# Long convolution: the next job's unfold ahead of this job's sums, forward transforms one job ahead

### What is the reference?

```
def long_conv(z, h_freq):
    L = z.shape[1]
    zf = jnp.fft.rfft(z.astype(jnp.float32), n=2 * L, axis=1)
    return jnp.fft.irfft(zf * h_freq, n=2 * L, axis=1)[:, :L].astype(z.dtype)

def hyena_branch(p_hy, sc_w, sc_b, flt, flt_bias):
    ...
    z = v
    for o, gate in enumerate((x1, x2)):
        z = gate * (long_conv(z, h_freq[:, o]) + flt_bias[o] * z)
    return z
```

### What does the change do?

The unfold becomes a function of its own. It writes into the buffer `y` of the job, and the joined values of a latent job go to a new buffer `z` in place of `level`. VectorE's order becomes: products of a job, gate of the job before, unfold of the next job, sums of the job. An unfold stays behind the sums where its forward needs the gate of two jobs earlier (`late`), which is so for the second order of the second layer. TensorE makes the forward of the next job behind the inverse of the job before, and the units of the latents are dealt out anew: some ahead of the next forward, most behind it, none behind the last inverse. Within `products` the two pairs of multiplications change places, and so do two of the operations in `sums`.

```diff
     if l < DEPTH - 1:
-        units = [(i, *part) for i in (*kv, *q) for part in (x, c)]
-        upon_forward = {0: [0], 1: [1], 2: [2], 3: [3], 4: [4], 5: [5], 6: [6], 7: [7]}
-        upon_inverse = {6: [8], 7: [9]}
+        steps = [((), ((kv0, x), (kv0, c))), ((), ((kv1, x), (kv1, c))), ((), ((0, c),)), ((), ((1, c),)),
+                 ((), ((0, x), (2, c))), ((), ((1, x),)), ((), ()), ((), ((2, x),))]
     else:
-        units = [(i, *part) for i in kv for part in (x, c)] + [(i, *x) for i in q]
-        upon_forward = {0: [0], 1: [1], 2: [3], 3: [5]}
-        upon_inverse = {0: [2], 1: [4], 2: [6]}
-    return units, upon_forward, upon_inverse
+        steps = [((), ((kv0, x), (kv1, x))), (((kv0, c),), ((0, x),)), (((kv1, c),), ((1, x),)), ((), ((2, x),))]
...
+    late = [o == 1 and order0[t, half] == i - 2 for i, (t, _, _, o, half) in enumerate(jobs)]
...
         @block.tensor
...
+            forward(0)
             for i in range(NJ):
-                forward(i)
-                latents(upon_forward.get(i, ()))
                 if i >= 1:
                     inverse(i - 1)
-                    latents(upon_inverse.get(i - 1, ()))
+                latents(ahead_of[i])
+                if i + 1 < NJ:
+                    forward(i + 1)
+                latents(behind[i])
             inverse(NJ - 1)
-            latents(upon_inverse.get(NJ - 1, ()))
...
-            def products(i):
+            def unfold(i):
...
-                    nc.vector.tensor_tensor(s["level"][:, 0].rearrange("p (i k) n -> p i k n", i=2), *by_slot, ALU.add)
-                    nc.vector.tensor_tensor(s["level"][:, 1].rearrange("p (k i) n -> p i k n", i=2), *by_slot, ALU.subtract).then_inc(s["z_done"], 1)
+                    nc.vector.tensor_tensor(level[:, 0].rearrange("p (i k) n -> p i k n", i=2), *by_slot, ALU.add)
+                    nc.vector.tensor_tensor(level[:, 1].rearrange("p (k i) n -> p i k n", i=2), *by_slot, ALU.subtract).then_inc(s["z_done"], 1)
...
+            def products(i):
...
-                nc.vector.tensor_tensor(u[:, :, :, 0], z[:, :, :, 0], h[:, :, :, 1], ALU.mult)
-                nc.vector.tensor_tensor(u[:, :, :, 1], z[:, :, :, 1], h[:, :, :, 0], ALU.mult).then_inc(s["u_done"], 1)
                 for c in range(2):
                     last = nc.vector.tensor_tensor(w[:, :, :, c], z[:, :, :, c], h[:, :, :, c], ALU.mult)
                 last.then_inc(s["products_done"], 1)
+                for c in range(2):
+                    last = nc.vector.tensor_tensor(u[:, :, :, c], z[:, :, :, c], h[:, :, :, 1 - c], ALU.mult)
+                last.then_inc(s["u_done"], 1)
...
+            unfold(0)
             for i in range(NJ):
                 products(i)
                 if i >= 1:
                     gate(i - 1)
+                if i + 1 < NJ and not late[i + 1]:
+                    unfold(i + 1)
                 sums(i)
+                if i + 1 < NJ and late[i + 1]:
+                    unfold(i + 1)
             gate(NJ - 1)
```

More of the change, by code:

```diff
@@ L14 @@
+import itertools
 import math
@@ L1133, in latent_units @@
 def latent_units(l):
-    kv, q = range(QC, QC + KVC), range(QC)
     x, c = spans(True)
+    kv0, kv1 = QC, QC + 1
     if l < DEPTH - 1:
-        units = [(i, *part) for i in (*kv, *q) for part in (x, c)]
-        upon_forward = {0: [0], 1: [1], 2: [2], 3: [3], 4: [4], 5: [5], 6: [6], 7: [7]}
-        upon_inverse = {6: [8], 7: [9]}
-    else:
-        units = [(i, *part) for i in kv for part in (x, c)] + [(i, *x) for i in q]
-        upon_forward = {0: [0], 1: [1], 2: [3], 3: [5]}
-        upon_inverse = {0: [2], 1: [4], 2: [6]}
-    return units, upon_forward, upon_inverse
+        steps = [((), ((kv0, x), (kv0, c))), ((), ((kv1, x), (kv1, c))), ((), ((0, c),)), ((), ((1, c),)),
+                 ((), ((0, x), (2, c))), ((), ((1, x),)), ((), ()), ((), ((2, x),))]
+    else:
+        steps = [((), ((kv0, x), (kv1, x))), (((kv0, c),), ((0, x),)), (((kv1, c),), ((1, x),)), ((), ((2, x),))]
+    units = [(i, *part) for step in steps for of in step for i, part in of]
+    ends = list(itertools.accumulate(len(of) for step in steps for of in step))
+    ranges = [range(first, past) for first, past in zip([0, *ends], ends)]
+    return units, ranges[0::2], ranges[1::2]
 def latent_loads(sp, l, w_in, latent, k):
@@ L1168, in conv_stage @@
             "latent_done", "raw_done"]
-    units, upon_forward, upon_inverse = latent_units(l)
+    late = [o == 1 and order0[t, half] == i - 2 for i, (t, _, _, o, half) in enumerate(jobs)]
+    units, ahead_of, behind = latent_units(l)
     own = [name for t, _, _ in streams for name in (f"dft{t}", f"h{t}", f"idft{t}") if name not in early]
@@ L1172, in conv_stage @@
     chunks = XT // 2
-    bufs += [("other", [P, chunks, 2 * HALF]), ("level", [P, 2, 4, HALF]), ("t", [P, 2, chunks, 2, HALF]),
+    bufs += [("other", [P, chunks, 2 * HALF]), ("z", [P, 2, chunks, 2, HALF]), ("t", [P, 2, chunks, 2, HALF]),
              ("u", [P, 2, chunks, 2, HALF]), ("y", [P, 2, 2, chunks, 2, HALF])]
@@ L1186, in _ @@
                 sp.wait_ge(s["products_done"], order0[t, 1] + 1)
+                sp.wait_ge(s["u_done"], order0[t, 1] + 1)
                 conv_load(sp, data, f"h{t}", l, 1, consts, dram)
@@ L1282, in raws, with other @@
                     nc.scalar.activation(raw[:, at:at + size], m.ps[:, 6 + n % 2, 0:size], ACT.Copy).then_inc(s["raw_done"], 1)
-            for i, (t, at, n, o, half) in enumerate(jobs):
-                J = n // P // 2
+            def other(i):
+                J = jobs[i][2] // P // 2
                 act.wait_ge(s["fwd_done"], i + 1)
@@ L1290, in _ @@
                 nc.scalar.activation(s["other"][:, 0:J], m.ps[:, 1:2 * J:2], ACT.Copy).then_inc(s["other_done"], 1)
[L1291 to L1294, removed]
+            other(0)
+            for i in range(NJ):
+                raws(ahead_of[i])
+                if i + 1 < NJ:
+                    other(i + 1)
+                raws(behind[i])
         @block.vector
@@ L1310, in products @@
                     dve.wait_ge(s["inv_done"], i - 1)
-                first, other = m.ps[:, 0:2 * J:2], s["other"][:, 0:J]
+                first, other, y = m.ps[:, 0:2 * J:2], s["other"][:, 0:J], s["y"][:, i % 2, :, 0:J]
                 if t == 0:
+                    level = y.rearrange("p s x c n -> p s (x c) n")
                     by_slot = [x.rearrange("p i (k n) -> p i k n", k=2) for x in (first, other)]
-                    nc.vector.tensor_tensor(s["level"][:, 0].rearrange("p (i k) n -> p i k n", i=2), *by_slot, ALU.add)
-                    nc.vector.tensor_tensor(s["level"][:, 1].rearrange("p (k i) n -> p i k n", i=2), *by_slot, ALU.subtract).then_inc(s["z_done"], 1)
-                    dve.wait_ge(s["z_done"], i + 1)
-                    halves = s["level"][:, :, 0:2], s["level"][:, :, 2:4]
+                    nc.vector.tensor_tensor(level[:, 0].rearrange("p (i k) n -> p i k n", i=2), *by_slot, ALU.add)
+                    nc.vector.tensor_tensor(level[:, 1].rearrange("p (k i) n -> p i k n", i=2), *by_slot, ALU.subtract).then_inc(s["z_done"], 1)
+                else:
+                    nc.vector.tensor_tensor(y[:, 0].rearrange("p j c n -> p j (c n)"), first, other, ALU.add)
+                    nc.vector.tensor_tensor(y[:, 1].rearrange("p j c n -> p j (c n)"), first, other, ALU.subtract).then_inc(s["z_done"], 1)
+            def products(i):
+                t, at, n, o, half = jobs[i]
+                J = n // P // 2
+                w, u, y = s["t"][:, :, 0:J], s["u"][:, :, 0:J], s["y"][:, i % 2, :, 0:J]
+                transfer, loaded = data[f"h{t}"]
+                h = transfer[:, :, :, :, half * HALF:(half + 1) * HALF]
+                dve.wait_ge(s["z_done"], i + 1)
+                if t == 0:
+                    z, level = s["z"][:], y.rearrange("p s x c n -> p s (x c) n")
+                    halves = level[:, :, 0:2], level[:, :, 2:4]
                     nc.vector.tensor_tensor(z[:, 0], *halves, ALU.add)
@@ L1321, in products @@
                 else:
-                    nc.vector.tensor_tensor(z[:, 0].rearrange("p j c n -> p j (c n)"), first, other, ALU.add)
-                    nc.vector.tensor_tensor(z[:, 1].rearrange("p j c n -> p j (c n)"), first, other, ALU.subtract).then_inc(s["z_done"], 1)
-                    dve.wait_ge(s["z_done"], i + 1)
+                    z = y
                 dve.wait_ge(loaded, 16 * (o + 1))
-                nc.vector.tensor_tensor(u[:, :, :, 0], z[:, :, :, 0], h[:, :, :, 1], ALU.mult)
-                nc.vector.tensor_tensor(u[:, :, :, 1], z[:, :, :, 1], h[:, :, :, 0], ALU.mult).then_inc(s["u_done"], 1)
                 for c in range(2):
@@ L1336, in sums @@
                 w, u, y = s["t"][:, :, 0:J], s["u"][:, :, 0:J], s["y"][:, i % 2, :, 0:J]
+                dve.wait_ge(s["products_done"], i + 1)
                 dve.wait_ge(s["u_done"], i + 1)
-                dve.wait_ge(s["products_done"], i + 1)
```

(9 more changed lines are left out.)

### Where does the old version spend its time?

One profiled execution on the slowest core, in us unless ns is written; L12 is line 12 of the kernel. 1 busy time (PEld: TensorE's weight loads), 2 busy tenths in 40 slices (PEclk: granted clock), 3 DMA queues, 4 the chain that ended last, 5 costly groups with the idle time before them and its releaser, 6 DMA issues. The chain is left out here.

```text
span 2796.5 us, 34389 instructions
## 1 busy us (share of the span) xinstructions
PE 2463.9 (88%) x12666; PEld 1514.5 (54%) x12666; DVE 1020.7 (36%) x1897; ACT 614.0 (22%) x1225; POOL 644.5 (23%) x600
## 2 busy tenths in 40 slices
PE   7997988899999996998888779889999869988886
PEld 2444656555555444555554457645687445555553
DVE  5454469345321235221111165934432341211113
ACT  4342210145111111221111132014310112211121
POOL 0002200166321001222221123026532022222221
PEclk9998999899999996999999989989999879999998
DMA  9872120102123507999999923012034389999995
GB/s 356 298 301 87 68 98 16 26 9 50 39 52 105 199 26 277 389 400 399 403 395 386 361 91 113 30 26 58 24 74 137 159 339 398 391 403 407 403 402 229
DMA packets 208824, 588.85 MB, mean 211 GB/s; under 512 B 47360, under 2 KB 108843, under 8 KB 158412
## 3 DMA queue, kind: packets, MB, share of 16 engines
q1 hardware_dynamic: 185109, 555.66, 53.0%
q0 software_dynamic: 22944, 31.52, 3.3%
q10 hardware_dynamic: 663, 0.27, 0.0%
HBM read 581.97 MB, written 51.51 MB: 227 GB/s over the span
## 5 line engine op out<-in xcount | busy, mean ns | idle before, releaser
L2399 PE MATMUL ps<-w,moe_xt 128*64 128x256 f32 x4096 | 492.0, 394 | 96.1 <-DMA w<-in_w_up_e 93.8
L2399 PEld LDWEIGHTS ps<-w,moe_xt 128*64 128x64 f32 x4096 | 321.0, 141 | 222.4 <-issue 103.2
L2520 POOL DMA_INDIRECT rows_out<-moe_rows_out,table x128 | 118.3, 925 | 738.5 <-DVE moe_rows_out L2582 721.7
L2620 DVE TENSOR_TENSOR moe_gated<-ps,moe_gated 64x256 f32<-64x256 f32 x128 | 54.5, 426 | 543.5 <-ACT moe_gated L2601 543.4
L2407 PE MATMUL ps<-w,moe_ht 128*64 128x512 f32 x1024 | 247.8, 605 | 1.6 <-issue 1.6
L2582 DVE COPY moe_rows_out<-ps 64x512 f32<-64x512 f32 x128 | 88.7, 693 | 268.0 <-PE ps L2407 268.0
L1607 POOL TENSOR_SCALAR attn_p<-attn_p,attn_rs 128x768 f32<-128x768 f32 (+1 forms) x80 | 155.1, 1947 | 81.5 <-DVE attn_rs L1776 81.0
L2601 ACT ACTIVATE moe_gated<-ps 64x256 f32<-64x256 f32 x128 | 48.0, 375 | 551.7 <-PE ps L2399 551.7
L2415 PEld LDWEIGHTS ps<-ident,moe_xg 64*128 64x128 f32 x1024 | 122.5, 200 | 68.0 <-issue 68.0
L2415 PE MATMUL ps<-ident,moe_xg 64*128 64x64 f32 x1024 | 139.8, 277 | 19.0 <-DMA moe_xg<-rows_in,rows 19.0
L2060 PE MATMUL ps<-w_out,mix 128*128 128x512 f32 x320 | 145.5, 615 | 8.1 <-PEq L145 8.1
(11 more groups left out here) (401 smaller groups left out, 3758.4 us busy)
## 6 DMA issues: line engine op xcount, KB each, us to landing
w<-in_w_gate_e SPq DMA_DIRECT2D x128, 1024.0 KB, 25.6
w<-in_w_up_e SPq DMA_DIRECT2D x128, 1024.0 KB, 29.4
w<-in_w_down_e SPq DMA_DIRECT2D x128, 1024.0 KB, 29.5
prep_w<-in_w_ada SPq DMA_DIRECT2D x24, 2048.0 KB, 13.7
w_merge<-in_w_in SPq DMA_DIRECT2D x32, 512.0 KB, 5.4
transfer<-prep_out POOLq DMA_DIRECT2D x10, 1024.0 KB, 6.7
y<-rows_out SPq DMA_DIRECT2D x20, 512.0 KB, 7.6
h<-transfer SPq DMA_DIRECT2D x4, 2048.0 KB, 10.8
```

The lines of the kernel that those rows point to most:

```text
L2399: last = nc.tensor.matmul(ps[k * SLOTS:(k + 1) * SLOTS, 0:DE], xt[:, c], wgu[:, k, c], start=c == 0, stop=c == KC - 1)
L2520: nc.gpsimd.indirect_dma_start(out=dram["y"], out_offset=bass.IndirectOffsetOnAxis(ap=m.table[0:SLOTS, j:j + 1], axis=0), in_=y[:, j % 2], ...
L2620: nc.vector.tensor_tensor(h[:, b % 2], m.ps[SLOTS:2 * SLOTS, b % 2, 0:DE], sg[SLOTS:2 * SLOTS, b % 2], ALU.mult).then_inc(s["h_done"], 1)
```

### What were the times without the change?

| what | us |
|---|---|
| median of three runs (lowest, highest) | 2797.31 (2796.94, 2806.82) |
| the profiled execution's own time | 2799.69 |
| its span in the trace | 2796.5 |
| TensorE busy in the span | 2463.9 |
| VectorE busy in the span | 1020.7 |
| first layer's convolution, 445 to 460 us: VectorE busy, TensorE busy | 14.83, 11.93 |
| second layer's, 1790 to 1800 us: VectorE busy, TensorE busy | 9.86, 10.00 |

### What did the forecast say?

The prediction took VectorE to set the pace in both convolutions. Added waits less saved stalls lost 4 us in the first layer, 0 in the second: 2801 us, range 2793 to 2807, within 0.5% at chance 0.95.

### What happened to the run time?

Change in run time: +0.24%.

The changed kernel took 2806.53 us (median of 20 runs, 2800.19 to 2812.57); the kernel before took 2799.35 us in 20 runs beside it. The ratio is 1.0024, with a 95% interval of 1.0017 to 1.0031: 6.7 us more by the ratio (0.0024 x 2799.35), at least 4.8 and at most 8.7.

A forecast was written before the change was run, and what follows sets the result against it.

The forecast's parts named there:

- The main step: Convolution stages: with an unfold ahead of the sums, VectorE waits for the next forward transform instead of working through the sums.
- That VectorE sets the pace, and the second layer loses nothing: Both convolutions: VectorE busy almost without break; second layer's second-order unfolds stay behind the sums, end as before: 0 change.
- A new wait of 3.3 us at the fifth job's unfold: First layer: TensorE and ScalarE need 6.5 us, VectorE has about 3.2 us of work: new wait of some 3.3 us.
- 1 us more at the second job's gate and 1.3 us at the next unfold: First layer: latent products of 512 and 256 columns before the second job's inverse cost about 1 us, then 1.3 us.
- Little lost at the end: First layer's end: a 512-column latent product holds the last inverse about 3 us, but nothing follows it, so little is lost.
- The sum of 4 us: First layer: the added waits, less the stalls saved, were estimated to lose 4 us.
- The forecast's bound on the gain: Both convolutions: only VectorE's waits, the last latent product and a few short stalls can be won, together under 10 us, 0.35%.
- the last product's 3.62: The last latent product ran 3.62 us behind the last inverse before the change; counted among what could be won.

### Why was the prediction right?

The forecast was no change beyond 0.5%, with 4 us lost, all in the first layer; measured were 6.7 us (4.8 to 8.7) of 2799, and the time of 2806.53 us lies in the range given, 0.5 us below its upper end. The main step, VectorE waiting for a forward transform, was right; that the sum came as near as it did is in part luck, as two of its terms were wrong in opposite directions (below).

**The main cause.** VectorE sets the pace in the convolution, and the change puts the next job's unfold, which needs a forward transform of TensorE, ahead of sums that could have run at once. In the first layer VectorE then waits. With nothing but the unfolds put back behind the sums, the first layer's stretch from the first unfold to the next stage fell from 119.3 to 110.0 us (113.0 before the change), and the whole time from 2806.53 to 2801.46 us: the early unfolds cost 9.2 us of the stretch. With the latent units put back instead, the stretch grew to 121.4 us and the time to 2811.67. With both put back, 114.0 us and 2799.32. So the new places of the units, the other part of the change, won some 2 to 4 us of the stretch (121.4 to 119.3 with the early unfolds, 114.0 to 110.0 without).

**That VectorE sets the pace, and the second layer loses nothing:** right. The second layer's stretch took 79.4 us before and 79.1 after. All its jobs are of the wide kind, whose products (two joins of 1.22 us and four products of 2.36 + 2.35 us, some 7 us) cover an inverse of 3.62 us, and its second-order unfolds stay behind the sums. It holds only with the new places of the units: with the old ones and the early unfolds its stretch took 83.9 us. There the early unfold waited 0.90 us, and the next inverse, which started after 7.41 us of idle time, took 6.42 us and made the third job's unfold wait 2.75 us.

**A new wait of 3.3 us at the fifth job's unfold:** right, 3.54 us where it had been 0.58, because inverse, forward and copy need 1.97 + 3.62 + 1.02 us one behind the other while VectorE has four products and a gate. With this one unfold behind the sums the stretch fell by 3.3 us to 116.0.

**1 us more at the second job's gate and 1.3 us at the next unfold, because two latent units now stand ahead of the second job's inverse:** wrong in its reason. The unfold waited 1.2 us and the gate 1.3 us (1.7 before), but with the unfolds put back behind the sums and the units left in their new places neither waited, and with the units put back alone both waited as long, 1.2 and 1.3 us. Both waits come from the early unfolds. The two units themselves were a gain: with the unfolds behind the sums this gate waited 1.4 us with the units' old places and not at all with the new, and the inverse behind them took 3.69 us (granted clock 1.00) where it had taken 5.38 (0.67).

**Little lost at the end:** right. A latent unit of 512 columns held the last inverse, as one had before, and the last gate waited 5.89 us where it had waited 3.76. But no unit ran behind that inverse any more. From VectorE's last sums to the next stage it took 499.08 - 491.41 = 7.7 us, against 496.39 - 488.11 = 8.3 before.

**The sum of 4 us:** too small by 2.3 in the first layer, with two wrong terms. For the early unfolds it had 3.3 us, at one place; they cost 9.2 (119.3 us against 110.0 with the unfolds alone put back). For the new places of the latent units it had 2.3 us lost; with the small parts they won 3.0 (113.0 before the change against those 110.0). The forecast left out that an unfold that is made early no longer fills VectorE's time between the start of an inverse and its gate. So the second job's gate waited 1.3 us, and the sixth job's gate 2.76 us where it had waited 1.44. The seventh job's gate waited 1.36 us for two reasons together. No latent unit stands behind the last job's forward any more, so TensorE was idle for 4.78 us, its clock stood at 0.50, and the seventh job's inverse took 3.75 us where it had taken 1.95; and the last job's unfold no longer stood ahead of the gate. Either alone gave no wait: with the unfolds put back this inverse took 3.48 us, with the units put back 2.02 us, and both times the gate did not wait. The unfolds of the sixth and the last job waited 0.70 and 0.34 us. With the other terms:

| VectorE in the first layer | change, us |
|---|---|
| unfolds: fourth job 1.19, fifth 3.54 for 0.58, sixth 0.70, eighth 0.34 | +5.2 |
| gates of the second, sixth and seventh job: 1.30 for 1.67, 2.76 for 1.44, 1.36 for 0 | +2.3 |
| from the last sums to the next stage: 7.67 for 8.28 | -0.6 |
| sum | +6.9 |

The stretch grew by 6.3 us. The 0.6 us between would fit the short stalls between dependent operations that the reordering takes away; they were not measured one by one.

The forecast's bound on the gain does not add up as it stands: the waits of 1.7, 1.4 and 3.8 us and the last product's 3.62 make 10.5 us, not "under 10". The sum of 4 us does not use it.

**What stays open.** With the unfolds behind the sums and the new places of the units, the first layer's stretch is 3.0 us shorter than before the change, but the whole time was 1.0002 of the kernel before (0.9991 to 1.0014), where 0.9989 would have been due. The interval just leaves that out. In the profiled executions the time between the two convolutions, where the kernels are the same, differs by more than this gain (1248.5 us in that run, 1246.8 before the change, 1244.0 to 1249.5 in all six). One trace of each cannot tell whether the gain is lost in a later stage or hidden by the spread of the runs (2793 to 2808 us).

### What carries over to other kernels?

Moving an operation earlier on the engine that sets the pace pays only if its input is there by then; otherwise independent work that stood ahead of it now stands behind a wait. Look at both of its neighbours: an early step gains a wait if its producer is late, and it leaves the gap that it used to fill (here, between the start of an inverse and its gate) empty. When an order is changed in two engines at once, put each back alone: here the early unfolds cost 7 to 9 us of the stage (114.0 to 121.4 us with the units' old places, 110.0 to 119.3 with the new), and the new places of the units won 2 to 4. A forecast of the sum alone would have come near without telling the two apart.

### What did the runs show of the hardware?

Work on TensorE for which nobody waits has a price and a worth for what stands behind it. Its price: a latent unit of 512 columns held the last inverse until 495.24, 3.8 us after its input was complete. Its worth: the seventh job's sixteen products took 3.75 us after 4.78 us of idle time (granted clock 0.50), 3.48 us after 3.15 us of idle time (0.55, with the unfolds put back), and 1.95 us right behind other products (1.00). The second job's inverse of sixteen products took 5.38 us (0.67) before and 3.69 us (1.00) with two latent units ahead of it. A granted clock between 0.50 and 1.00 is a mean over the time of these products.
